# A hybrid encoder block on one core: first four key tiles k-outer in small blocks, input squares on ScalarE, two row scales moved to the scores

## What was changed

1. **Start k-outer.** The first four units are cut into eight blocks b of two kt (2b and 2b + 1) for all four tiles. Blocks 0 and 1 are cut once more, one kt each. `mem` comes in four pieces of 128 KB and six of 256 KB, each with the weights that belong to it (pieces of 128 and 256 KB, in runs of 512 B and 1 KB per partition). SP issues 28 transfers, ACT three (the gains and two weight pieces). PE takes kt by kt, four tiles each. ACT and DVE make `alt_hi`, `alt_lo` and the weights' parts in the same order.
2. **Squares by ACT.** `square_in`, four instructions of 128 x 1024 for `mem` (beside blocks 4 to 7) and four for `x` (beside units 8 to 11). DVE adds them (`sum_in`, `fold_in`). POOL does nothing with them. The transfer of `x` moves from POOL's queue to SP's, behind unit 5.
3. **Row scales to the scores.** Keys and memory queries are evacuated by the TENSOR_REDUCE alone. The key's scale is multiplied onto the scores (128 x 512) in `m_maximum`, and the query's goes into the scale of the exponential, as a column.
4. **Order.** Key tiles 4 to 6 use banks 4 to 6. The first four value units come ahead of the recurrent input, 12 stay behind it. The preparation of `x` is spread over units 13 to 19, `softplus` moves to U_XB + 1. `decay` and `recur` of tile c share one unit each: units 2, 3, 5, 6, 8, 9, 11. The roots move to units 1 and 7.

```diff
-            def squares(raw, landed, count):
-                ...
-            squares(mem_raw, mem_landed, 0)
-            squares(x_raw, x_landed, 16)
...
+            for b in range(FINE):
+                for kk in range(2):
+                    n = 2 * b + kk
+                    mem_piece(n, n, 1)
+                    for half in range(1 if b == 0 else 2):
+                        dst, src = start_piece(b, kk, 1, half)
+                        sp.dma_start(dst, src).then_inc(start_loaded[n], 16)
+            for b in range(FINE, START):
+                mem_piece(FINE + b, 2 * b, 2)
+                for half in range(2):
+                    dst, src = start_piece(b, 0, 2, half)
+                    sp.dma_start(dst, src).then_inc(start_loaded[FINE + b], 16)
...
+            def square_in(raw, n):
+                a.activation(in_sq[:, n, :, :], raw[:, 4 * n:4 * n + 4, :], ACT.Square).then_inc(in_squared, 1)
...
+            for b in range(START):
+                for kk in range(2):
+                    mem_hi(2 * b + kk)
+                    if b < FINE:
+                        fine_hi(b, kk)
+                if b >= FINE:
+                    hi_block(b, b % RING, b // 2, 0)
+                if b >= 4:
+                    square_in(mem_raw, b - 4)
...
-                if u in (3, 10):
-                    roots(u // 8)
+                if u in (1, 7):
+                    roots(u // 7)
...
+            for b in range(START):
+                for kk in range(2):
+                    mem_lo(2 * b + kk)
+                    if b < FINE:
+                        fine_lo(b, kk)
+                if b >= FINE:
+                    lo_block(b, b % RING, b // 2)
+
+            def sum_in(first, n):
+                dve.wait_ge(in_squared, 4 * first + n + 1)
+                v.tensor_tensor(in_sq[:, 0, :, :], in_sq[:, 0, :, :], in_sq[:, n, :, :],
+                                ALU.add).then_inc(in_summed, 1)
+                dve.wait_ge(in_summed, 3 * first + n)
+
+            def joined_evac(dst, b):
+                v.tensor_reduce(dst, b[:, :].rearrange("p (e t) -> p t e", e=2), AX.X,
+                                ALU.add).then_inc(dve_evacs, 1)
...
-            for u in range(16):
-                c = (u - 2) // 2
-                if u % 2 == 0 and c >= 0:
-                    decay(c)
+            decays = {2: 0, 3: 1, 5: 2, 6: 3, 8: 4, 9: 5, 11: 6}
+            for u in range(12):
+                if u in decays:
+                    decay(decays[u])
                 lo_unit(U_MV + u)
                 if u < 2:
                     conv(LT - 2 + u)
-                if u % 2 and c >= 0:
-                    recur(c)
+                if u in decays:
+                    recur(decays[u])
...
             def m_maximum(hd):
                 dve.wait_ge(m_scores, hd + 1)
-                link(v.tensor_reduce(msmall[:, 0, :], bank[4][:, :].rearrange("p (a m) -> p a m", a=2),
-                                     AX.X, ALU.max))
-                v.tensor_scalar(msmall[:, 1, :], msmall[:, 0, :], -(D // MH) ** -0.5, None,
-                                ALU.mult).then_inc(m_max, 1)
+                if hd >= 1:
+                    dve.wait_ge(m_turned, hd)
+                v.tensor_tensor(mp[:, :, :], bank[4][:, :].rearrange("p (a m) -> p a m", a=2),
+                                rms_inv[:].unsqueeze(1).broadcast_to([P, 2, T]), ALU.mult).then_inc(m_scaled, 1)
+                dve.wait_ge(m_scaled, hd + 1)
+                link(v.tensor_reduce(msmall[:, 0, :], mp[:, :, :], AX.X, ALU.max))
+                v.tensor_tensor(msmall[:, 1, :], msmall[:, 0, :], q_scale[:, 1, :], ALU.mult).then_inc(m_max, 1)
...
+            for b in range(START):
+                for kk in range(2):
+                    kt = 2 * b + kk
+                    if b < FINE:
+                        pe.wait_ge(w_lo_ready if kk else fine_lo_ready, b + 1)
+                    elif kk == 0:
+                        pe.wait_ge(w_lo_ready, b + 1)
+                    pe.wait_ge(mem_lo_ready, kt + 1)
+                    for m in range(4):
+                        ins = product(bank[m][:, :], alts, b % RING, 2 * m + kk, kt, kt == 0, kt == KT - 1)
+                ins.then_inc(blocks_used, 1)
+            for u in range(4, 8):
+                if u == 7:
+                    pe.wait_ge(dve_evacs, 1)
+                unit(U_MK + u, bank[u if u < 7 else 3][:, :], alts)
```

More of the change, by code:

```diff
@@ L432, in hi_unit, with take_rms @@
                 hi_block(u * 2 + 1, (2 * s + 1) % RING, s, count)
-            def take_rms(n):
+            def take_rms(n, taken):
                 act.wait_ge(sums_ready, n)
-                if n > 2:
-                    act.wait_ge(inv_ready, n - 1)
+                if taken:
+                    act.wait_ge(inv_ready, taken)
                 a.activation(rms[:], bank[7][:, 0:T], ACT.Sqrt, bias=eps_t[:, 0:1],
                              scale=1.0 / D).then_inc(rms_ready, 1)
[L442 to L447, removed]
@@ L603, in _ @@
                 if u == 1:
-                    act.wait_ge(blocks_used, 2 * (U_MV + 12) + 8)
-                    for tt in range(2):
-                        a.activation(mem_v[:, tt, 1536:2048], bank[2 + tt][:, :], ACT.Copy,
-                                     scale=rms_col[:, 1, tt:tt + 1]).then_inc(act_evacs, 1)
+                    value_evac(3, U_MV + 11)
                 if u >= 2:
@@ L1183, in sums @@
             def sums():
-                t.matmul(bank[7][:, 0:T], ones[:, :], sq_sum[:, :], start=True, stop=True).then_inc(sums_ready, 1)
-            pe.wait_ge(consts_ready, 3)
-            for half in range(2):
-                kts = range(half * KB, half * KB + KB)
-                for n in range(4):
-                    waits = [(k, mem_lo_ready, k + 1) for k in kts] if n == 0 else ()
-                    half_unit(4 * half + n, n, bank[n][:, :], alts, kts, KT - 1, waits)
-                    if half == 1 and n == 2:
-                        pe.wait_ge(sq_ready, 1)
-                        sums()
-                        for tt in range(2):
-                            ins = t.matmul(bank[7][:, T + tt:T + tt + 1], sq_sum[:, tt * P:tt * P + P],
-                                           ones[:, 0:1], start=True, stop=True)
-                        ins.then_inc(sums_ready, 1)
@@ L1202, in _, with col_sums @@
-            for u in range(4, KT // 2):
+                return t.matmul(bank[7][:, 0:T], ones[:, :], sq_sum[:, :], start=True, stop=True)
+            def col_sums():
+                for tt in range(2):
+                    ins = t.matmul(bank[7][:, T + tt:T + tt + 1], sq_sum[:, tt * P:tt * P + P],
+                                   ones[:, 0:1], start=True, stop=True)
+                return ins
+            for b in range(START):
+                for kk in range(2):
+                    kt = 2 * b + kk
[7 more added lines that the diff above has]
+                ins.then_inc(blocks_used, 1)
@@ L1214, in gates, with value_unit @@
+            def value_unit(n, part, u):
+                for half in range(2):
+                    b = 2 * u + half
+                    kt0 = 4 * part + 2 * half
+                    value_block(b, b % RING, [bank[2 * (n % 2) + tt][:, :] for tt in range(2)], 512,
+                                alt_hi, alt_lo, range(kt0, kt0 + 2))
+            pe.wait_ge(dve_evacs, 14)
+            for part in range(4):
+                value_unit(0, part, U_MV0 + part)
             def gates(c):
@@ L1361, in _ @@
                     pe.wait_ge(summed, KT)
-                    sums()
+                    col_sums().then_inc(sums_ready, 1)
                 if j in (4, 8, 12):
```

380 lines of the change are left out of this document (210 added, 170 removed).

## The computation

```
n    = rmsnorm(x);   proj = n @ w_in
y    = [ rglru(conv(proj[:1024]), gate) ; sliding_window_attention(q, k, v) ]
h    = x + y @ w_out
memn = rmsnorm(mem)                                   # over the 2048 features of each memory row
q = rmsnorm(h) @ w_mq;   k, v = split(memn @ w_mkv)   # 4 heads of 512
h = h + softmax(q k^T / sqrt(512)) v @ w_mo
h = h + (silu(g) * u) @ w_down,  [g, u] = rmsnorm(h) @ w_gate_up
out = rmsnorm(h)

rmsnorm(x) = x / sqrt(mean(x^2) + eps) * gain
```

## Where the time went without the edit

| what | value |
|---|---|
| time, median of 3 runs | 1474.89 us (1474.59 to 1475.21) |
| span of the profiled execution | 1471.9 us, 3.0 us less than the median |
| PE busy | 1428.1 us, 97% of the span |
| DVE, ACT, POOL busy | 968.6 (66%), 646.5 (44%), 141.7 us (10%) |
| DMA | 261.3 MB, mean 178 GB/s |
| chain that ended last | PE 95%, DVE 4%, ACT 1% |

### One profiled run, no edit

How to read it: one execution, slowest core, us unless ns; L and a number is a source line. 1 busy time by engine, 2 the same in 40 slices (tenths; PEclk the granted TensorE clock), 3 DMA queues, 4 the chain that set the end, 5 groups by cost and what they waited for, 6 DMA issues and landing times.

```text
span 1471.9 us, 22640 instructions
## 1 busy us (share of the span) xinstructions
PE 1428.1 (97%) x8328; PEld 1249.5 (85%) x8328; DVE 968.6 (66%) x1253; ACT 646.5 (44%) x877; POOL 141.7 (10%) x166
## 2 busy tenths in 40 slices
PE   4799999999999999999999999999999999999996
PEld 2689988999898888888888888888888888888885
DVE  7888677556567766567676766676667664444444
ACT  4244554456744443334544444444444444443431
POOL 7400110001112200022100000000000000010011
PEclk9899999999999999999999999999999999999998
DMA  7455445453455544345555455545554545555551
GB/s 259 163 195 176 167 172 197 174 174 142 139 223 182 195 162 157 115 148 195 177 194 190 181 191 180 192 178 193 178 193 177 195 169 183 185 200 187 182 183 57
DMA packets 37311, 261.31 MB, mean 178 GB/s; under 512 B 4336, under 2 KB 4352, under 8 KB 7952
## 3 DMA queue, kind: packets, MB, share of 16 engines
q1 hardware_dynamic: 36720, 255.91, 49.2%
q0 software_dynamic: 544, 4.76, 1.0%
HBM read 258.56 MB, written 2.10 MB: 177 GB/s over the span
## 4 chain that ended last, share of the span: by engine, by line
PE 95%; DVE 4%; ACT 1%; DMA 0%; DVEq 0%; issue 0%; SPq 0%; ACTq 0%
PE bank L1159 47%; PE bank L1160 24%; PE bank L1161 3%; PE bank L1162 3%; PE bank L1163 3%; PE bank L1158 3%; PE bank L1245 2%; PE bank L1243 2%; PE bank L1244 2%; DVE alts L782 2%; PE bank L1157 1%; PE o_bank L1350 1%; PE bank L1329 1%; DVE w_lo L762 1%; PE o_bank L1300 1%; PE bank L1221 0%
## 5 line engine op out<-in xcount | busy, mean ns | idle before, releaser
L762 DVE TENSOR_TENSOR w_lo<-stage,w_hi 128x1024 fp32r<-128x1024 f32 x488 | 588.0, 1214 | 398.1 <-ACT w_hi L420 397.4
L420 ACT CAST w_hi<-stage 128x1024 fp32r<-128x1024 f32 x488 | 502.9, 1032 | 414.8 <-PE bank L1160 152.5
L1159 PE MATMUL bank<-acts,w_hi 128*128 128x512 f32 x1560 | 555.9, 399 | 0.0
L1160 PE MATMUL bank<-acts,w_lo 128*128 128x256 f32 x1560 | 438.1, 281 | 0.0
L1159 PEld LDWEIGHTS bank<-acts,w_hi 128*128 128x128 f32 x1560 | 293.4, 188 | 66.9
L1160 PEld LDWEIGHTS bank<-acts,w_lo 128*128 128x128 f32 x1560 | 295.3, 189 | 4.7
L1159 PE MATMUL bank<-alts,w_hi 128*128 128x512 f32 x720 | 264.7, 407 | 29.2 <-DVE alts L782 18.5
L1159 PE MATMUL bank<-hids,w_hi 128*128 128x512 f32 x688 | 242.2, 395 | 0.0
L1160 PE MATMUL bank<-alts,w_lo 128*128 128x256 f32 x720 | 205.6, 285 | 0.0
L1160 PE MATMUL bank<-hids,w_lo 128*128 128x256 f32 x688 | 193.5, 281 | 0.0
L1159 PEld LDWEIGHTS bank<-alts,w_hi 128*128 128x128 f32 x720 | 138.7, 193 | 64.5 <-issue 11.4
(11 more groups left out here) (182 smaller groups left out, 1234.8 us busy)
## 6 DMA issues: line engine op xcount, KB each, us to landing
stage<-w_units SPq DMA_DIRECT2D x195, 1024.0 KB, 4.8
stage<-w_down SPq DMA_DIRECT2D x32, 1024.0 KB, 4.9
stage<-w_down SPq DMA_DIRECT2D x16, 768.0 KB, 4.2
mem_raw<-memT SPq DMA_DIRECT2D x4, 512.0 KB, 9.1
x_raw<-xT POOLq DMA_DIRECT2D x1, 2048.0 KB, 8.0
h<-xT POOLq DMA_DIRECT2D x1, 2048.0 KB, 10.2
outT<-h SPq DMA_DIRECT2D x3, 512.0 KB, 2.7
stage<-w_units SPq DMA_DIRECT2D x2, 512.0 KB, 6.3
```

The source lines that it names most:

```text
L420: a.copy(w_hi[:, slot, 0:tiles * P], stage[:, stage_slot, half * KB * P:(half * KB + tiles) * P]).then_inc(w_hi_ready, 1)
L762: v.tensor_tensor(w_lo[:, slot, 0:tiles * P], stage[:, stage_slot, half * KB * P:(half * KB + tiles) * P], w_hi[:, slot, 0:tiles * P].bitc ...
L1159: t.matmul(out, wh, pair[:, :, kt, :], start=first, stop=False)
L1160: return t.matmul(out[:, 0:T], wl, pair[:, 0, kt, :], start=False, stop=False)
```

## Forecast, written ahead of the run

The prediction took PE, busy 97% of the span, as the bound, with the gain in its start's waits and half pace. Span 1471.9 - 31.3 (start) + 5.1 (new wait) = 1445.7, plus 3.0 is 1448.7; likeliest 1448.5, range 1442.5 to 1454 us.

## On the chip

Change in run time: -1.6%.

| kernel | median, us | lowest to highest | ratio to the kernel before |
|---|---|---|---|
| before, same chip | 1475.05 | 1474.59 to 1475.99 | |
| changed | 1450.61 | 1449.51 to 1451.78 | 0.9838 [0.9824, 0.9853] |

The change saves 24.4 us, 1.6%. The profiled execution has a span of 1447.6 us and took 1449.51, so 1.9 us lie around the span, not the 3.0 that I took. The forecast was 1448.5, the span 1445.7. The total is near, but two of its terms are wrong by 3.9 and 2.7 us, in opposite directions.

A forecast was written before the change was run, and what follows sets the result against it.

The forecast's parts named there:

- What bounds the kernel, and the mechanism of the gain: Start: PE idles because DVE and POOL, both reading SBUF, hold each other up; DVE's remainders take 2008 ns, not 480.
- First matmul: Start of the kernel: PE's first matmul comes at about 6.7 us, not at 10.83.
- Unit 4 at 31.1: End of start: PE runs through four units, 6.7 + 22.4 + 2.0 = 31.1 us instead of 63.0; gain 31.3.
- My rival of small, slow pieces: Start: DMA stays at 230 GB/s throughout because pieces are small; 1453 us, chance 0.15.
- The rival in which the pieces do not overlap: Start: 31 pieces land one behind the other, 96 us; kernel slower, about 1520 us, chance 0.03.
- POOL as nearly silent: Sign expected in the profile after: POOL does almost nothing until the recurrence.
- Squares on ACT: Beside blocks and units: eight squares cost ACT 8.4 us, covered by a ring of four blocks ahead of PE.
- Row scales: Attention heads: one extra 0.69 us multiplication each, hidden in the last head by 0.5 us; cost 0, bound 0.5.
- The new wait: Before value unit 3: PE waits 3.1 us for POOL's multiplier(0) and DVE's recur(0), plus a 2.0 us resumption; cost 5.1.
- The price of a resumption: After a PE idle time: matmuls run at 1.2 instead of 2.4 GHz, costing 2.0 us.
- The sum: Whole kernel: 1471.9 - 31.3 + 5.1 = 1445.7 us of span, 1448.7 with 3.0 us added.
- Around the span: Outside the profiled span: the median exceeds the span by 3.0 us.

The follow-up runs named there:

- experiment 1: The kernel before with POOL's squares and their additions left out, sums of squares a constant, old order of the start; 1448.04 us, ratio 0.9821.
- the six of the table: Two profiles each of the changed kernel, it with late gate weights, and it with ordered weights; spans 1447.6, 1451.6, 1446.4, 1448.5, 1448.3, 1449.1 us.
- contig_wg: Changed kernel with the first four units' weights laid out in piece order and the gate weights' clearing and loading behind the start; 1447.54 us, ratio 0.9814.
- korder_pool: Changed kernel with all eight squares and their additions back on POOL, gate weights again behind them; 1462.32 us, ratio 0.9925.
- experiment 9: Four kernels profiled again unaltered: changed, late gate weights, ordered weights, all together; spans 1451.6, 1448.5, 1449.1 and 1441.2 us.
- wg_late: Changed kernel with POOL's clearing and loading of the gate weights put behind the start; 1448.96 us, ratio 0.9827.
- best: Changed kernel with ordered weights, late gate weights and POOL's multiplier(0) ahead of gate inputs 6 and 7; 1443.41 us, ratio 0.9789.
- contig: Changed kernel with the first four units' weights laid out in piece order, one transfer per piece, gate weights still early; 1450.38 us, ratio 0.9838.

## Review

### Why the prediction was right, and where it was not

- **What bounds the kernel, and the mechanism of the gain.** Right, and shown by experiment 1: 2008 ns to 481. The Trainium skill, "SBUF — State Buffer", section "SBUF: two separate sides", describes the port pair that VectorE and GpSimd share as an exclusive lock, held for the whole instruction, when a VectorE operation has two SBUF inputs and the GpSimd operation reads SBUF. The trace is in line with it: the subtraction of 3.36 us in the earlier trace rows ended 1.1 us behind POOL's addition, about its own length of 1.2. What the trace adds is the price in a mean over overlapping and free moments: 4.2 times beside four squares and their additions in the old order, 2.5 times in the new one.
- **First matmul.** Forecast 6.7 us; 6.39 in the first profile and 6.21 to 7.21 over the others with this start.
- **Unit 4 at 31.1.** This is the step that failed: "So I take PE as running through", on a DMA of 230 and then 411 GB/s. It began at 34.98. Subtracting the waits of 0.89 and 3.04 leaves 31.05, so the use side of the sum was right and the supply side wrong. The 411 came from pieces of 512 KB, issued well ahead and with no gate weights beside them. I also left out SP's issues: block 2's weights leave its queue only at 9.0 us, and with the median 7.5 us to landing that puts them at 16.5, not at the 11 of my sum of bytes. My rival of small, slow pieces (230 GB/s throughout, 1453) had the direction and not the cause: pieces of 256 and 512 KB in rows of 2 and 4 KB run at 400. The rival in which the pieces do not overlap did not come true: the start's pieces landed a median of 7.5 us after issue with several in flight. The Trainium skill's "DMA: Bandwidth & Descriptors", section "Anatomy of one DMA", from which I took an estimate of 77 us for the start, describes transfers that GpSimd issues; these were SP's and ACT's, and the start ended at 34.98. In the start 28.0 us were gained, 27.4 net of the sums, not 31.3.
- **A moved step that I did not see.** The diff takes the squares off POOL, and all that stood behind them in POOL's queue moves forward by some 57 us, the four gate transfers among them. I had listed POOL as nearly silent. It was, as a busy engine; as an issuer of transfers it was not.
- **Squares on ACT.** Forecast 1.05 us each, taken from the cast; measured 1.05 to 1.06, without a table load. PE has no wait behind them.
- **Row scales.** Forecast at 0. The multiplication takes 0.69 us, and in the last head the division ends 0.27 us before PE's transposes, where I had left 0.5. Hidden, and PE's list has no wait there. No run took this part alone.
- **The new wait.** Forecast 3.1 us plus a resumption of 2.0; measured 2.42 us, and the resumption in five of the eight profiles with that wait (the six of the table, `contig_wg` with half pace, `korder_pool` with full). The chain was right and 0.7 us too long. My argument for the fall was one idle time of 2.66 us that had it and one of 1.77 that had not the earlier trace rows. That was too little: a threshold was read into what experiment 9 shows to vary from one execution to the next.
- **The price of a resumption.** The 2.0 us came from the stretch at 27.33 of the kernel before, 7.59 - 5.59 us, and I took it for what a resumption costs. It was not one. PE's matmuls ran at half pace from the first at 10.83 us until about 31, and only then at full pace; the row's granted clock of 1.00 does not show it, because the trace's clock has no entry before the first rise:

```profile
28.14 0.63 PE L1159 MATMUL bank<-alts,w_hi 128*128 128x512 f32 x1
...
31.97 0.39 PE L1159 MATMUL bank<-alts,w_hi 128*128 128x512 f32 x1
```

  In the changed kernel this opening half pace lasts from 6.39 to 9.4 us, in `wg_late` from 7.21 to 11.9, so it costs 1.5 to 2.3 us (estimates, half of the time) and differs between kernels with the same start. The size of 2.0 happened to fit both this and the falls behind later waits. That it did no harm to the sum is luck.
- **The sum.** Start -27.4 in place of -31.3, wait +2.4 in place of +5.1: 1446.9 by the measured terms against a span of 1447.6; 0.7 us stay unexplained. The error of 3.9 us in the start was met by 2.7 at the value units and 1.1 around the span. The total was better than its parts deserved.
- **Around the span.** 1.9 us and not 3.0, in the kernel before as well as after; by that the profiled execution of before took 1473.8 us, 1.1 below the median against which I set it.

What stays open: how much of the ordered weights' gain is run length and how much is SP's time, for which a kernel with short runs and few issues would be needed; whether the gate weights' cost comes from their rows or from their 64 partitions; and the 162 GB/s of `best` from 6 to 8 us. For the last the trace has a candidate: in that stretch 11 packets of the 8 KB transfer of `sink_b` (128 rows of 64 B, from POOL) took 1.09 us each, 45% of the DMA engines' busy time. No run moves it.

### What to carry to other kernels

Before weighing a new order of work, look for an engine whose one instruction form has two durations in the same trace, and ask who was busy beside the slow ones: here that alone was worth 21 of 24 us, in a kernel where the visible symptom was "waits for `alt_lo`". When work is taken off a queue, write down what moves up in it, transfers above all, and where they now land. And when a sum needs a bandwidth, take it from transfers with the same run length and the same company.

### What the runs showed of the hardware

- Transfers of 128 KB to 64 partitions, with 256 B in a row, lower the rate of everything that is in flight with them: 403 GB/s before, 229, 218 and 247 while they last, 400 behind them, at a DMA share of 1.0 to 1.1 throughout (`contig`); moved to 28 us they do the same at 32 to 40 us (`contig_wg`).
- Weights in runs of 1 KB, with `mem` in rows of 2 KB between them, moved 360 GB/s at a share of 1.08; weights with 4 KB in a row, 395 to 410 at 1.02 to 1.05.
- An issue on SP took 0.60 us for a piece in runs of 512 B or 1 KB, 0.43 at the least for one in long rows, with 0.45 to 0.75 for several of them.
- Behind a PE wait of 1.4 to 3.0 us the granted clock fell or stayed, in different executions of the same kernel; it stayed once behind 3.04 us and fell once behind 1.82. Half pace then lasted between 3 and 4 us and cost somewhat under 2.
- DVE's `alt_lo` beside POOL's work took 2008 ns (old order) or 1181 ns (k-outer) in the mean, 481 without it; the 128 x 1024 subtraction 2154 against 1223.
